# A hybrid decoder layer: half-width levels in the delta rule's inverse, gate sums in split bf16, work moved between engines

## The edit

1. In the inverse, from level 4 on the products `y`, and at all levels from 1 on the products `v` and `u`, are formed only for the 64 of 128 columns that change, packed in PSUM and written back with strides by the evictions. The masks of levels 4 to 6 are packed alike, and these levels have `Z` buffers of their own.
2. The cumulated gates are formed once a tile (`gt`), not once a block (`gc`), and for the broadcast over rows (`gcb`) they are split into three bf16 parts, on partitions 0, 32 and 64, that one bf16 product adds up again.
3. `xB` and `pnB` run on ScalarE alone; half of the last scaling (`y`) too, with the gain multiplied in at the PSUM eviction `dw`; the small steps of `es`, `den` and of the output norm go to GpSimd, and `po` is one operation of 1024 elements, not two of 512.
4. The tables of places are new for all engines.

```diff
-                    p = bank("gc", VD.at("gc", n))
-                    mm(out=p[:, 0:4], lhsT=Umat, rhs=gcol[:, b, :], start=True, stop=True).then_inc(*PD.up("gc"))
...
                     p = bank("gcb", VD.at("FE", n), AD.at("glb", n))
+                    w.wait_ge(*V_gt.at("l", t))
                     for h in range(4):
-                        i = mm(out=p[:, hs[h]], lhsT=gcol[:, b, h:h + 1].to_broadcast([128, 128]), rhs=Umat, start=True, stop=True)
+                        i = mm(out=p[:, hs[h]], lhsT=pick[0:80, 4 * b + h:4 * b + h + 1].to_broadcast([80, 128]), rhs=gct[0:80, :], start=True, stop=True)
...
+            def gt(t):      # TensorE
+                w.wait_ge(*V_g.at("g", t))
+                p = take(BANK["gt", t], V_gt.at("l", t))
+                mm(out=p[0:80, 0:128], lhsT=gcol3[:, :], rhs=Umat, start=True, stop=True).then_inc(*P_gt.up("r"))
+                mm(out=p[:, 128:144], lhsT=Umat, rhs=gcol3[:, 0:16], start=True, stop=True).then_inc(*P_gt.up("c"))
...
+                cp(out=gcc, in_=v3(p[:, 128:144], NB, 4)).then_inc(*V_gt.up("c"))      # gt on VectorE
+                cp(out=gct[0:80, :], in_=p[0:80, 0:128]).then_inc(*V_gt.up("h"))
+                w.wait_ge(*V_gt.at("h", t))
+                tt(out=p[0:80, 0:128], in0=p[0:80, 0:128], in1=gct[0:80, :], op=ALU.subtract).then_inc(*V_gt.up("r"))
+                w.wait_ge(*V_gt.at("r", t))
+                cp(out=gct[32:64, :], in_=p[32:64, 0:128]).then_inc(*V_gt.up("m1"))
+                cp(out=gct[64:80, :], in_=p[64:80, 0:128]).then_inc(*V_gt.up("m2"))
+                w.wait_ge(*V_gt.at("m2", t))
+                tt(out=gct[64:80, :], in0=p[64:80, 0:128], in1=gct[64:80, :], op=ALU.subtract).then_inc(*V_gt.up("l"))
...
                         for h in range(4):      # y of a level
-                            i = mm(out=p[:, hs[h]], lhsT=S["G"][:, h, :], rhs=S["V"][:, h, :], start=True, stop=True)
+                            if l < 4:
+                                i = mm(out=p[:, hs[h]], lhsT=S["G"][:, h, :], rhs=S["V"][:, h, :], start=True, stop=True)
+                            else:
+                                i = mm(out=packed1(p[:, 64 * h:64 * h + 64], l), lhsT=S["G"][:, h, :], rhs=half1(S["V"][:, h, :], l, 0), start=True, stop=True)
...
-                                i = mm(out=p[:, hs[h]], lhsT=S["U"][:, h, :], rhs=S["Z"][:, h, :], start=True, stop=True)
+                                i = mm(out=packed1(p[:, 64 * h:64 * h + 64], l), lhsT=S["U"][:, h, :], rhs=half1(Z[:, h, :], l, 0), start=True, stop=True)
...
-                            i = mm(out=p[:, hs[h]], lhsT=S["Z"][:, h, :], rhs=S["U"][:, h, :], start=True, stop=True)
+                            if l == 6:
+                                i = mm(out=p[0:64, 64 * h:64 * h + 64], lhsT=Z[:, h, :], rhs=S["U"][:, h, 64:128], start=True, stop=True)
+                            else:
+                                i = mm(out=packed1(p[:, 64 * h:64 * h + 64], l), lhsT=Z[:, h, :], rhs=half1(S["U"][:, h, :], l, 1), start=True, stop=True)
...
-                        fn(out=S["V"], in_=pb(f"v{l}"), func=AF.Copy).then_inc(*AD.up(f"v{l}"))
+                        fn(out=half(S["V"], l, 0), in_=packed(v3(ps[2 * j + DN_PAR[f"v{l}"]][:, 0:256], 4, 64), l), func=AF.Copy).then_inc(*AD.up(f"v{l}"))
...
-                    tt(out=S["Z"], in0=pb(f"y{l}"), in1=mk[:, l, :].unsqueeze(1).to_broadcast([128, 4, 128]), op=ALU.mult).then_inc(*VD.up(f"z{l}"))
+                        if l < 4:
+                            i = tt(out=S["vn"], in0=pb(f"y{l}"), in1=mk[:, 128 * l:128 * l + 128].unsqueeze(1).to_broadcast([128, 4, 128]), op=ALU.mult)
+                        else:
+                            m = mk[:, 256 + 64 * l:320 + 64 * l].unsqueeze(1).to_broadcast([128, 4, 64])
+                            if l == 6:
+                                i = tt(out=S["Z6"], in0=p, in1=m, op=ALU.mult)
+                            else:
+                                w.wait_ge(*V_pk.at("i"))
+                                i = tt(out=half(Zl[j][l - 4], l, 0), in0=packed(p, l), in1=packed(m, l), op=ALU.mult)
...
             def pnB(t, b):      # ScalarE; xB alike
-                if b % 2 == 0:
-                    w.wait_ge(*G_rs.at("r", 4 * t + b))
...
+                w.wait_ge(*G_rs.at("r", 4 * t + b))
+                if t:
+                    w.wait_ge(*V_po.at("y", PO_NO["p2", t - 1, NB - 1]))
+                    w.wait_ge(*A_yp.at("y", t * NB - 1))
...
+                fn(out=xn[:, b, :], in_=xh[:, b, :], func=AF.Copy, scale=pn_r[:, b:b + 1]).then_inc(*A_xn.up(f"x{b}"))
...
-            def pnB(t, b):      # VectorE; xB alike
-                if b % 2:
...
-                    ts(out=xn[:, b, :], in0=xh[:, b, :], scalar1=pn_r[:, b:b + 1], scalar2=None, op0=ALU.mult).then_inc(*V_xn.up(f"x{b}"))
...
+            def post(kind, t, b):      # ScalarE
+                fn(out=yt[n % 2][:, 0:512], in_=y2s[:, b, :], func=AF.Copy, scale=po_r[n % 2][:, 0:1]).then_inc(*A_yp.up("y"))
...
-                    stt(out=yt[n % 2][:, 0:512], in0=y2s[:, b, :], scalar=r[:, 0:1], in1=g2w[:, 0:512], op0=ALU.mult, op1=ALU.mult)
...
-                cp(out=y2s[:, b, :], in_=ps[BANK["dw", t, 0, 0, b]]).then_inc(*V_y0.up("c"))
+                tt(out=y2s[:, b, :], in0=ps[BANK["dw", t, 0, 0, b]], in1=g2w[:, 0:512], op=ALU.mult).then_inc(*V_y0.up("c"))
...
-                for c0 in (0, 512):
-                    i = tt(out=xh[:, b, c0:c0 + 512], in0=xh[:, b, c0:c0 + 512], in1=yt[n % 2][:, c0:c0 + 512], op=ALU.add)
-                i.then_inc(*G_po.up("x"))
+                tt(out=xh[:, b, :], in0=xh[:, b, :], in1=yt[n % 2], op=ALU.add).then_inc(*G_po.up("x"))
```

More of the change, by code:

```diff
@@ L28 @@
 C_ID, C_U, C_M2, C_J, NCONST = 0, 128, 256, 384, 512
+NMASK = 4 * 128 + 3 * 64
 NX = 384
@@ L67, in _host_consts @@
             sel[32, xx] = 1.0
-    lm = np.zeros((128, 7 * 128), np.float32)
+    lm = []
     for l in range(7):
@@ L73, in _host_consts @@
         z = np.eye(128) - m
-        lm[:, l * 128:(l + 1) * 128] = z.T if l == 0 else z
-    return c, sel, lm
+        if l > 3:
+            z = z.reshape(128, 64 // n, 2, n)[:, :, 0, :].reshape(128, 64)
+        lm.append(z.T if l == 0 else z)
+    return c, sel, np.ascontiguousarray(np.concatenate(lm, axis=1), dtype=np.float32)
 class Sig:
@@ L142, in r4, with half, half1, packed @@
     return u[:, 0:512].rearrange("p (h i) -> p h i", h=4)
+def half(x, l, bit):
+    return x.rearrange("p h (n two s) -> p h n two s", two=2, s=1 << l)[:, :, :, bit, :]
+def half1(x, l, bit):
+    return x.rearrange("p (n two s) -> p n two s", two=2, s=1 << l)[:, :, bit, :]
+def packed(x, l):
+    return x.rearrange("p h (n s) -> p h n s", s=1 << l)
+def packed1(x, l):
+    return x.rearrange("p (n s) -> p n s", s=1 << l)
 def col4(c):
@@ L158 @@
[L158 to L169, removed]
@@ new lines @@
+up.11.1@4=183.196 up.12.0@6=189.765 up.12.1@5=189.784 up.13.0@4=193.355 up.13.1@7=196.895 up.14.0@5=198.516 up.14.1@6=199.948 up.15.0@1=202.574
+up.15.1@6=205.517 up.16.0@7=206.075 up.16.1@5=207.132 up.17.0@2=208.783 up.17.1@6=212.049 up.18.0@4=213.041 up.18.1@1=213.293 up.19.0@6=219.580
+up.19.1@7=220.116 up.20.0@3=221.185 up.20.1@4=221.727 up.21.0@6=223.409 up.21.1@5=226.976 dw.0.0.0@7=227.263 dw.0.0.1@4=228.694 dw.0.0.2@6=233.924
+gw.1@0=233.940 dw.0.0.3@5=237.428 dw.0.1.0=238.141 dw.0.1.1=240.673 dw.0.1.2=241.061 dw.0.1.3=241.175 dw.0.2.0=242.351 dw.0.2.1=243.341 dw.0.2.2=245.467
@@ L251 @@
+po.p2.1=299.614 pr.p2.3=301.476 po.p2.2=327.670 po.p2.3=347.672 adal.2=398.206
     """,
@@ new lines @@
+7:dn.1.7.0=1812.212 7:dn.0.9.0=1813.818 7:dn.1.8.0=1814.216 7:dn.0.10.0=1818.199 7:dn.1.9.0=1818.615 7:dn.1.10.0=1818.972 7:dn.0.11.0=1822.261
+7:dn.1.11.0=1824.868 7:dn.0.12.0=1825.427 7:dn.0.13.0=1828.987 7:dn.1.12.0=1832.284 7:dn.0.14.0=1833.320 7:dn.0.15.0=1835.611 7:dn.1.13.0=1837.775
+7:at.2.4@6=1838.561 7:at.1.7@0=1839.602 7:dn.0.16.0=1840.738 7:dn.1.14.0=1842.413 7:dn.1.15.0=1845.385 7:at.2.5@3=1846.461 7:at.3.2@4=1848.468
+7:at.3.3@2=1849.441 7:dn.0.17.0=1850.008 7:at.2.6@4=1853.277 7:dn.1.16.0=1853.582 7:at.3.4@0=1853.775 7:dn.0.18.0=1855.431 7:dn.0.19.0=1857.733
@@ new lines @@
+7:up.7.1@6=2111.285 7:up.8.0@0=2115.081 7:up.8.1@3=2115.843 7:up.9.0@7=2115.896 7:up.9.1@0=2116.185 7:up.10.0@5=2116.586 7:up.10.1@4=2117.925
+7:up.11.0@0=2118.032 7:up.11.1@5=2120.027 7:up.12.0@6=2120.173 7:up.12.1@0=2125.053 7:up.13.0@5=2126.174 7:up.13.1@6=2130.774 7:up.14.0@2=2133.106
+7:up.14.1@0=2133.188 7:up.15.0@3=2137.482 7:up.15.1@1=2139.553 7:up.16.0@7=2140.177 7:up.16.1@5=2141.281 7:dw.0.0.0@4=2142.333 7:up.17.0@0=2144.451
+7:up.17.1@2=2144.981 7:up.18.0@6=2145.049 7:up.18.1@3=2147.322 7:up.19.0@2=2150.275 7:up.19.1@7=2160.451 7:dw.0.0.1@0=2160.604 7:up.20.0@1=2161.908
@@ new lines @@
+7:up.20.1@6=2162.314 7:dw.0.0.2@3=2164.622 7:dw.0.0.3@2=2167.108 7:up.21.0@6=2167.897 7:dw.0.1.0=2174.312 7:up.21.1@7=2174.409 7:dw.0.1.1=2176.814
```

(134 more changed lines are left out.)

747 lines of the change are left out of this document (409 added, 338 removed).

## What the kernel has to compute

```python
gc = jnp.cumsum(g, axis=-1)                     # per chunk and head
diff = gc[..., :, None] - gc[..., None, :]
decay = jnp.where(incl, jnp.exp(jnp.where(incl, diff, 0.0)), 0.0)
lower = jnp.where(strict, jnp.einsum('bhncd,bhnmd->bhncm', k_beta, k) * decay, 0.0)
sol = lax.linalg.triangular_solve(eye + lower, rhs, left_side=True, lower=True)
...
o = rms_norm(o, norm_w) * jax.nn.silu(zf)       # per head, gated
...
u = rms_norm(h, norm_ffn_pre[l]) * (1.0 + sc2) + sh2
y = conv_ffn(u, ffn_w_up[l], ffn_conv_w[l], ffn_w_down[l])
h = h + g2 * rms_norm(y, norm_ffn_post[l])
```

## Baseline

| | |
|---|---|
| time, median of 3 | 2553.76 us |
| profiled execution: its own time / span of the slowest core | 2563.25 / 2561.7 us |
| spans of the eight cores | 2533.5 to 2561.7 us |
| granted TensorE clock, mean of each core | 0.934 to 0.941 |
| TensorE busy | 2248.4 us (88%) |
| VectorE busy | 1627.0 us (64%) |
| ScalarE busy | 1434.4 us (56%) |
| GpSimd busy | 1280.7 us (50%) |
| TensorE's share of the chain that ended last | 67% |

### One profiled run, no edit

The page is one execution under the profiler, slowest core; times in us unless marked ns, Lnnn a source line. Parts: engine busy times, 40 slices in busy tenths (PEclk is TensorE's granted clock), DMA queues, the critical chain, the costliest instruction groups (busy, mean ns, idle before and its releaser), DMA issues.

```text
span 2561.7 us, 48045 instructions; the slowest of 8 cores (2533.5 to 2561.7 us)
## 1 busy us (share of the span) xinstructions
PE 2248.4 (88%) x14138; PEld 1203.9 (47%) x14138; DVE 1627.0 (64%) x3198; ACT 1434.4 (56%) x3216; POOL 1280.7 (50%) x1309
## 2 busy tenths in 40 slices
PE   4766878898789998999989998999989998998796
PEld 2344434454344553555445554555455554554343
DVE  1664547755387566875688566866688567864272
ACT  2443456844378544764578545764578446753371
POOL 1333245652376635663476525763466526653463
PEclk9878988999889998999989998999989998998898
DMA  9951773587837866465523344334523443333342
GB/s 178 161 100 40 159 120 50 100 159 181 202 79 180 193 199 189 124 170 185 170 99 117 130 144 163 108 120 141 185 95 116 136 160 121 116 112 112 132 149 90
DMA packets 60440, 351.26 MB, mean 137 GB/s; under 512 B 6899, under 2 KB 8092, under 8 KB 33308
## 3 DMA queue, kind: packets, MB, share of 16 engines
q1 hardware_dynamic: 46652, 257.69, 29.4%
q0 software_dynamic: 13536, 90.49, 21.2%
HBM read 390.39 MB, written 48.26 MB: 171 GB/s over the span
## 4 chain that ended last, share of the span: by engine, by line
PE 67%; DVE 11%; issue 7%; DMA 7%; ACT 4%; POOL 3%; DVEq 0%; ACTq 0%; SPq 0%; POOLq 0%
PE ps L968 33%; PE ps L1226 11%; PE ps L1203 3%; PE ps L1176 2%; DMA wr<-wts 2%; DMA rN<-escr 2%; DVE ps L1688 2%; DMA wsc_md<-wr 2%; DVE rA L1684 2%; PE ps L1190 2%; PE ps L1111 2%; PE ps L1125 2%; PE ps L1013 1%; PE ps L1121 1%; PE ps L1087 1%
## 5 line engine op out<-in xcount | busy, mean ns | idle before, releaser
L968 PE MATMUL ps<-uT,wr 128*128 128x512 bf16 x4928 | 1139.2, 382 | 30.7 <-DVE rA L1649 6.2
L968 PEld LDWEIGHTS ps<-uT,wr 128*128 128x128 bf16 x4928 | 469.4, 98 | 562.4 <-issue 64.8
L1226 PE MATMUL ps<-wr,rH 128*128 128x512 bf16 x1408 | 324.2, 379 | 0.4 <-DVE rF L1848 0.4
L2058 POOL TENSOR_TENSOR rF<-rF 128x511 f32<-128x511 f32 x176 | 222.9, 1269 | 141.1 <-DVE rF L1848 106.1
L2050 POOL TENSOR_TENSOR rH<-rF 128x512 bf16<-128x512 f32 x176 | 223.6, 1271 | 120.4 <-ACT rF L1501 112.3
L1649 DVE SCALAR_TENSOR_TENSOR rA<-ps,vec,rA 128x509 f32<-128x509 f32 (+2 forms) x288 | 211.9, 747 | 74.4 <-ACT hdn L1348 54.3
L1226 PEld LDWEIGHTS ps<-wr,rH 128*128 128x128 bf16 x1408 | 133.7, 98 | 139.9 <-issue 1.8
L2043 POOL TENSOR_TENSOR xh<-xh,rH 128x512 f32<-128x512 f32 x128 | 166.1, 1318 | 35.3 <-DVE rH L1827 32.8
L1770 DVE TENSOR_TENSOR rN<-ps,mk 128x512 bf16<-128x512 f32 x192 | 130.1, 685 | 73.6 <-PE ps L1111 73.1
L1487 ACT ACTIVATE rF<-ps,vec 128x510 f32<-128x510 f32 x176 | 121.6, 691 | 68.6 <-POOL rH L2050 40.3
L2030 POOL TENSOR_TENSOR rH<-rH 128x512 bf16<-128x512 f32 x64 | 73.8, 1154 | 165.2 <-DVE rH L1806 159.6
(11 more groups left out here) (225 smaller groups left out, 4177.7 us busy)
## 6 DMA issues: line engine op xcount, KB each, us to landing
wr<-wsc_up SPq DMA_DIRECT2D x61, 1024.0 KB, 5.1
wr<-wts POOLq DMA_DIRECT2D x54, 1024.0 KB, 12.3
wr<-wsc_dn SPq DMA_DIRECT2D x22, 1024.0 KB, 4.9
wr<-wts POOLq DMA_DIRECT2D x25, 768.0 KB, 11.3
wr<-wsc_ma SPq DMA_DIRECT2D x22, 768.0 KB, 4.6
wr<-wsc_md SPq DMA_DIRECT2D x22, 768.0 KB, 5.2
xh<-x SPq DMA_DIRECT2D x32, 512.0 KB, 5.7
out<-xh SPq DMA_DIRECT2D x32, 512.0 KB, 4.8
```

The source lines that it names most:

```text
L968: i = mm(out=p, lhsT=wu[:, kc, c0:c0 + 128], rhs=uT[t % 2][:, kc, :], start=kc == 0, stop=kc == KC - 1)
L1226: i = mm(out=p, lhsT=hidT[:, fc, blk(b)], rhs=wd[:, f, :], start=fc == 0, stop=fc == NPAIR - 1)
L2058: tt(out=acc, in0=acc, in1=fft[pr % 2][:, 1:T], op=ALU.add).then_inc(*G_up.up("v"))
```

## Timing with the edit

Run time went down by 3.1%.

The changed kernel takes 2473.45 us, the median of 3 runs (2472.49 to 2480.82), against 2553.76 before: a ratio of 0.969, with a 95% interval of 0.9656 to 0.9725.

The account below looks back on a forecast made before the run. The prediction took TensorE to bound the kernel in a steady tile. Its terms, 38 + 26 + 12 - 8 = 68 us, led from 2554 to about 2486 us, in a range of 2436 to 2540.

Parts of the forecast that it names:

- TensorE bounds the steady tile: In a steady tile of 287 us TensorE is busy 271.65; only shortening its own work or waits reaches the end.
- The gate sums in bf16, 38 us: TensorE's row sums of the gates: 50.2 us in f32 would cost 12.5 in bf16, so 38 us go.
- The narrow products, 26 us: Inverse: 1,792 products stream 64 columns instead of 128, 52 us at most; half counted for full weight loads, 26 us.
- The evictions, 12 us of idle time: Inverse: half-width evictions on VectorE and ScalarE, mostly hidden; 1.5 of about 15 us idle per tile saved, 12 in all.
- The ScalarE chain at the tile's start, 8 us given back: Tile's start: four normalised blocks scaled by ScalarE alone, not shared with VectorE; about 1 us lost per tile, 8 in all.
- The way to a slower kernel: New order and tile-start ScalarE chain open about 10 us idle TensorE per tile, much at lower clock: 2566 us; slower 0.09.

## Review

### Why the prediction was right, and which of its terms were mis-sized

The main cause of the 3.1% is the narrower inverse, its products and its evictions together, on a TensorE that was busy about 270 of each 287 us: 55.3 of the 78.5 us. Measured one part at a time, by the mean span of all cores, from 2467.2 us back to 2545.7:

- 28.1 us come back when the products of the inverse stream 128 columns again and nothing else is undone;
- 27.2 us more when the evictions are full width too;
- 18.4 us more when the broadcast gate sums are f32 again (22.7 us when they alone are put back);
- 4.8 us are left for the gate sums once a tile, the work moved between engines and the new places together (a ratio of 0.9968 to the kernel before, 0.9952 to 0.9985).

TensorE's busy and idle times for a whole run are, below, means of six cores of one profiled execution of each kernel; the rows of a single line are of the slowest core.

**TensorE bounds the steady tile.** Right: its busy time fell from 2238.8 to 2153.9 us and its idle time stayed (313.2 and 311.7). With products, evictions and f32 gate sums as before, VectorE still had 77 us less work (1550.0 us for 1627.0), and that, with the new places and the rest, made 4.8 us.

**The gate sums in bf16, 38 us.** Mis-sized. The busy rows fell by 35.7 us (50.2 to 14.5), as forecast, but such rows hold the latency behind each group, which the next products overlap. From start to start a block's four products went from 0.95 to 0.23 us, and 32 blocks at 0.72 make 23 us; with the f32 products put back alone the mean span rose by 22.7 us.

**The narrow products, 26 us.** Near the 28.1 measured, but by luck. Halving the saving for the weight loads was unfounded: 64 columns cost 30 ns instead of 56 from start to start, so 1,792 products save 26 ns each, 46 us. With the wide products put back TensorE's busy time rose by only 36.7 us, since 14.3 us less of it was at 1.2 GHz (an estimate of 7 us regained), and its idle time fell by 10.0, 7.6 of it ahead of the inverse's own products: behind a shorter product the wait until its eviction has ended is longer.

**The evictions, 12 us of idle time.** This is the term that failed most: 27.2 us. They were taken as mostly hidden, as TensorE idles only 15 us per steady tile. With full width under products of 128 columns, VectorE and ScalarE had 98 us more work (48 and 50), and 27.2 of it reached the end: TensorE's idle time rose by 21.4 us, 11.8 of them ahead of the inverse's own products, and its busy time by 7.0. What the evictions are worth under narrow products was not measured.

**The ScalarE chain at the tile's start, 8 us given back.** Not seen. The forecast counted four blocks of a tile; the change moves the scaling for both normalisations, eight blocks. Idle time ahead of the second normalisation's transposes was 17.4 us before, 8.2 of it on VectorE's scaling and 7.7 on ScalarE's, and 17.8 us after, 15.4 of it on ScalarE's: the wait changed its releaser, not its length. Ahead of the first's it was 7.4 us before and 7.2 after. What sharing the scaling again would give was not measured.

The errors were opposite in sign. In the order of the list above: 20 us too much for the gates, 2 and 15 too few for the products and the evictions, 8 that were not given back, and 5 us of the rest that had no term: 10 us net. So 2486 us were forecast and 2473 measured, inside 2436 to 2540, and part of that closeness is luck.

**The way to a slower kernel**, that the new order opens 10 us of idle time per tile, much of it at the lower clock, did not come. With gates, products and evictions as before, idle time was 9.4 us longer in the whole run than in the old kernel, so a little of it is there. The clock went the other way: TensorE's busy time at 1.2 GHz fell from 218.3 to 176.4 us, and the mean granted clock of the eight cores was 0.944 to 0.946 in each of eight executions, against 0.934 to 0.939 in nine of the kernel before. A long product follows the last after 427 ns at that level and after 216 at 2.4 GHz (middle values over the six cores), so about half of the 41.9 us was regained, an estimate of 21, against 19.8 us less busy time measured. The gate sums once a tile add little: their busy rows fell from 12.8 to 5.9 us, but from start to start they went from 0.14 us a block to 0.39 a tile, 4.5 to 3.1 us in all. Which of the moved steps or places lifted the clock was not tried. In the changed kernel the busy time at 1.2 GHz is 185.9 us.

### What to carry to other kernels

On a saturated TensorE, price a shorter product by its start-to-start time in the timeline, not by busy time or mean duration: here the one said 23 us for the gates and the other 36, and the kernel with the f32 products put back took 22.7 us more by the mean span and 27 by the slowest core. In a serial chain of product and eviction, halve both: with the evictions alone halved 27 of the 55 us were there; the products alone were not tried. Work taken from an engine that is 64% busy is worth little (5 of 79 us here, net of what the new order gave and cost) until it ends a wait of the bounding engine. And beside busy and idle time, read how much of the busy time is at the lower clock: a new order can gain 20 us there and lose half of it again in idle time, and the sum hides both.
